# The first block of a three-block forward pass: mixers between input tiles, biases through DRAM, output layers by halves

## The chip, the core and the metric

The kernel runs on one core of a Trainium2 chip. The metric is device time in microseconds (us) of one execution; a run's time is that of its execution on the chip, and the median of several runs is given. Five engines work side by side, each through its own list in order: TensorE (PE; its weight loads are PEld), VectorE (DVE), ScalarE (ACT), GpSimd (POOL) and SyncE (SP). They wait for each other on semaphores. A DMA is issued by ScalarE or SyncE and runs beside them.

## What is computed

Three blocks in a row on 256 tokens of width 1024, in float32. Only the first block is touched by the change. It has two layers and a last norm:

```python
def first_block(x, ...):
    h = x
    for layer in range(DEPTH):
        hn = rmsnorm(h, norm_gain[layer])
        if layer % 2 == 0:
            h = h + even_layer(hn, ..., rel_bias)
        else:
            h = h + odd_layer(hn, ..., rel_bias)
    return rmsnorm(h, final_gain)

def even_layer(hn, w_in, ...):
    proj = hn @ w_in                                  # 1024 x 2832
    aq, ak, av, a_down, a_gate, bq, bk, bv, b_gate = split_cols(proj, EVEN_SPLITS)
    log_a = jax.nn.log_sigmoid((a_down @ gla_w_up + gla_b_up)) / GLA_TAU
    oa = gla_chunked(...)                             # linear attention, 4 heads
    oa = rmsnorm(oa, gla_gain) * jax.nn.silu(a_gate)
    ob = swa_attention(..., sinks, rel_bias) * jax.nn.silu(b_gate)   # 8 heads
    return jnp.concatenate([oa, ob], axis=-1) @ w_out

def odd_layer(hn, w_in, w_out, rel_bias):
    cq, ck, cv, c_gate = split_cols(hn @ w_in, ODD_SPLITS)           # 1024 x 2560
    oc = moba_attention(..., rel_bias)                # at 256 tokens: causal, 8 heads
    return (oc * jax.nn.silu(c_gate)) @ w_out
```

Both attentions add a bias that depends on the distance of query and key alone (`rel_bias` by bucket of distance), so a head's 256 by 256 bias is one vector, shifted by one place in each row.

## The kernel before

**Chunks.** All large weights come as one stream of chunks of 1 MB, 128 rows by 2048 columns, that SP loads by halves into a ring of three slots (L202). ScalarE casts each half to `high` (L227), VectorE subtracts to get `low` (L236), and TensorE makes three matmuls for each product, high by high, low by high and high by low (`times`, L251 to L253). A chunk is 256 output columns by all eight k tiles, so for two tiles of 128 tokens TensorE does 48 matmuls of 256 columns. ScalarE and VectorE split two chunks ahead.

**The even layer** is a row of stages. Norm; 12 input chunks (`linear_pe`); then the bias vectors (two matmuls, `bias_vectors_pe`, stored to DRAM by `bias_vectors_act`, L953); the linear attention (`gla_pe` and its twins); the bias tiles (`load_bias_act` loads them from DRAM with one place of shift per partition, rows in reverse order, and eight matmuls with a flip matrix put the rows right, L986); the heads turned (L679); the sliding-window attention over eight heads in a pipeline of three steps (`attend_pe`: scores L748, transposes L760, weighing L775); the result turned (L349) and split into `xT`; four output chunks, whose results VectorE adds to `h` (L313).

**The odd layer** is the same with 10 input chunks and one attention; its bias loads stand ahead of its norm on ScalarE, its flips ahead of its input chunks.

**The second block's mixer** is already written in the other manner, with helpers that the change takes over: `chunk_pe` (one input chunk, with a call between its two token tiles), `step_pe` with `exp_act`, `spread_act`, `mask_dve`, `out_dve` (one step of an attention: scores of head s, weighing of s-2, transposes of s-1), `Jobs` (heads to be turned), `half_pe` and `half_dve` (an output chunk that holds half of the rows and 512 columns, in two parts).

The order is written out by hand, engine by engine, in `block1_pe`, `block1_act` and `block1_dve`; each engine runs its list in order, so a wait holds whatever stands behind it.

Of the kernel before, what the change touches and what calls it, by code (L numbers as in the profile page):

```python
# [13 lines left out]
P = 128  # L14
# [22 lines left out]
N_IN1, N_OUT, N_ODD, N_IN2, N_CIN, N_IN3 = 12, 4, 10, 12, 8, 10  # L37
# [9 lines left out]
def layout(*fields):  # L47
# [9 lines left out]
    ("ident", P), ("flip", P), ("tri", P), ("same", P), ("half", 2), ("tril", P), ("causal", P + SEQ),  # L57
# [37 lines left out]
class Flow:  # L95
# [19 lines left out]
    "counted diff ends evac expd exped exps ffn_added final_done final_loaded first flip_a flip_v flipped gated "  # L115
    "gated_mm gla_done gla_made gla_scored half_made heads_a heads_turned heads_v idx_added idx_made index_roped "
    "kd_made kept ki_copied ki_turned kr_copied kr_turned kv_added left logged masked masked_l meta_loaded mixed "
    "mla_roped normed ones_set out_stored outed p_loaded params parts_high parts_low plain pool_roped pos_loaded "
    "probs_turned prod prod_out qk_roped reduced relu_made root route_made routed router_loaded row_loaded scored "
    "silus small_made small_out soft spatial_done spatial_loaded spread squared states stored summed topped "  # L120
    "turned var_made var_sq weighed wsn_ready xs_made z_made z_read").split()


class Kernel:


    def __init__(self, nc, args, out):
# [23 lines left out]
        self.u = nc.dram_tensor("bias_vectors", [2, 8, 512], F32).ap()  # L151
# [519 lines left out]
def heads_pe(T, k, jobs):  # L671

    for n, (sources, dst) in enumerate(jobs):
        if n >= 4:
            T.e.wait_ge(*T.next(k.s["heads_a" if n % 2 else "heads_v"]))
        at = 0
        for src, rows in sources:
            width = src.shape[-1]
            ins = T.e.transpose(k.ps[0:width, n % 4, at:at + rows], src, k.const("ident", rows)[:, 0:rows])  # L679
            at += rows  # L680
        T.tell(ins, k.s["heads_turned"])
    left = len(jobs) - 4 if len(jobs) > 4 else 0
    T.next(k.s["heads_v"], (len(jobs) + 1) // 2 - (left + 1) // 2)
    T.next(k.s["heads_a"], len(jobs) // 2 - left // 2)


# [5 lines left out]


def head_copy(k, n, sources, dst):
    rows = sum(r for _, r in sources)
    return dst, k.ps[0:sources[0][0].shape[-1], n % 4, 0:rows]


def heads_act(A, k, jobs):
    for n, (sources, dst) in enumerate(jobs):  # L700
        turned = A.next(k.s["heads_turned"])
        if n % 2:
            A.e.wait_ge(*turned)
            A.tell(A.e.copy(*head_copy(k, n, sources, dst)), k.s["heads_a"])


def heads_dve(V, k, jobs):
    for n, (sources, dst) in enumerate(jobs):
        turned = V.next(k.s["heads_turned"])
        if n % 2 == 0:  # L710
            V.e.wait_ge(*turned)
            V.tell(V.e.tensor_copy(*head_copy(k, n, sources, dst)), k.s["heads_v"])
# [13 lines left out]
class Attention:  # L726


    def __init__(self, heads, nk, q, kk, values, blocks, scale, bias, out, dv, sink=None, gate=None):
        self.heads, self.nk, self.q, self.kk, self.values, self.blocks = heads, nk, q, kk, values, blocks  # L730
        self.scale, self.bias, self.out, self.dv, self.sink, self.gate = scale, bias, out, dv, sink, gate
        self.whole = [b for b in range(len(blocks)) if blocks[b][1] == P]
        self.keys = [nk - P, nk]


# [4 lines left out]
def attend_pe(T, k, a):  # L740

    ps, ident = k.ps, k.const("ident")

    def scores(h):
        if h >= 2:
            T.e.wait_ge(*T.next(k.s["masked_l"]))
        for t in range(NT):
            ins = T.e.matmul(ps[:, 2 * (h % 2) + t, 0:a.keys[t]], a.q(h, t), a.kk(h)[:, 0:a.keys[t]],  # L748
                             start=True, stop=True)
        T.tell(ins, k.s["scored"])  # L750

    def transpose(h):
        bank = 4 + 2 * (h % 2)
        T.e.wait_ge(*T.next(k.s["soft"]))
        if h >= 2:
            T.e.wait_ge(*T.next(k.s["outed"]))
        for t in range(NT):
            for n, b in enumerate(a.whole[:t + 1]):
                col = a.blocks[b][0]
                ins = T.e.transpose(ps[:, bank, (t * NT + n) * P:(t * NT + n + 1) * P],  # L760
                                    k.logit[:, h % 2, t, col:col + P], ident)
            for col, rows in a.blocks:
                if rows < P:
                    ins = T.e.transpose(ps[0:rows, bank + 1, t * P:(t + 1) * P],
                                        k.logit[:, h % 2, t, col:col + rows], ident)
        T.tell(ins, k.s["probs_turned"])

    def weigh(h):
        bank = 5 + 2 * (h % 2)
        T.e.wait_ge(*T.next(k.s["spread"]))  # L770
# [8 lines left out]
    for s in range(a.heads + 2):  # L779
        if s < a.heads:  # L780
            scores(s)
        if 0 <= s - 1 < a.heads:
            transpose(s - 1)
# [223 lines left out]

class Gla:

# [2057 lines left out]
```

## Time and profile before

| | us |
|---|---|
| median of 3 runs (2247.12 to 2253.76) | 2251.35 |
| the profiled execution | 2250.94 |
| its span on the core | 2249.5 |

| engine | busy us | share |
|---|---|---|
| TensorE | 2010.8 | 89% |
| VectorE | 1420.9 | 63% |
| ScalarE | 1213.0 | 54% |

The span is the time from the first to the last instruction; the run's time is a little longer. Busy shares are means over stages of different kinds. The granted clock (PEclk) is a share of TensorE's full 2.4 GHz: 1.00 is that, 0.50 is 1.2 GHz. Times in the views are counted from the start of the span. In a timeline row stand start, length, engine, line, operation, tiles out<-in, count, and in brackets the idle time before it and what ended it.

### The profile page before, as it was taken

What the parts mean: (1) busy time and instruction counts of PE and PEld (TensorE: products, weight loads), DVE (VectorE), ACT (ScalarE), POOL (GpSimd) and SP (SyncE); (2) the same over time, 40 slices, a digit from 0 to 9 for tenths busy, and PEclk for the clock granted to TensorE, in tenths of its full rate; (3) what the DMA queues carried; (4) which work ended last, traced back from release to release, by engine and by line L of the source; (5) the groups of instructions that cost most, each with busy time, mean ns of one, the idle gap of its engine ahead of it and who ended that gap; (6) DMA issues with size and microseconds to landing.
All of it is one profiled execution on the core that took longest, in us unless ns stands there. A gap on an engine that the chain in (4) does not pass through costs nothing.

```text
span 2249.5 us, 38929 instructions
## 1 busy us (share of the span) xinstructions
PE 2010.8 (89%) x13655; PEld 1802.6 (80%) x13655; DVE 1420.9 (63%) x2187; ACT 1213.0 (54%) x1975; POOL 30.5 (1%) x60
## 2 busy tenths in 40 slices
PE   6878987979997896999999999999999668998997
PEld 6747877969996786888888888889886557867996
DVE  4344455575454475888888888888885445654444
ACT  4434454444434454777777777777774344444443
POOL 0000000000000000000000000000000010400000
PEclk9867998989998997999999999999999779998999
DMA  6413323444553452989898989898997323223552
GB/s 232 132 38 100 126 86 108 132 134 150 185 176 128 144 166 65 346 312 346 309 348 314 347 315 349 311 340 316 334 339 254 100 85 113 76 65 126 183 185 85
DMA packets 128192, 450.07 MB, mean 200 GB/s; under 512 B 15095, under 2 KB 19720, under 8 KB 128106
## 3 DMA queue, kind: packets, MB, share of 16 engines
q1 hardware_dynamic: 120096, 437.31, 56.3%
q10 hardware_dynamic: 8010, 11.59, 1.6%
q8 instruction: 57, 0.93, 0.2%
q14 instruction: 29, 0.24, 0.0%
HBM read 447.77 MB, written 1.08 MB: 200 GB/s over the span
## 4 chain that ended last, share of the span: by engine, by line
PE 66%; DVE 14%; ACT 9%; issue 8%; DMA 2%; ACTq 1%; DVEq 0%; SPq 0%
PE ps L251 19%; PE ps L252 18%; PE ps L253 18%; DVE low L236 4%; ACT high L227 4%; DMA ring<-in_stream 2%; DVE xT_low L374 2%; PE ps L1398 1%; ACT work L410 1%; PE ps L2167 1%; PE ps L349 1%; DVE work L581 1%; PE ps L2131 1%; PE ps L1383 1%; DVE smallT_low L586 1%
## 5 line engine op out<-in xcount | busy, mean ns | idle before, releaser
L236 DVE TENSOR_TENSOR low<-ring,high 128x1024 fp32r<-128x1024 f32 x834 | 986.3, 1221 | 332.7 <-ACT high L227 329.5
L251 PE MATMUL ps<-high,xT_high 128*128 128x256 f32 (+1 forms) x3336 | 974.3, 292 | 30.5 <-DVE xT_low L374 17.9
L252 PE MATMUL ps<-low,xT_high 128*128 128x256 f32 (+1 forms) x3336 | 960.2, 288 | 0.0
L253 PE MATMUL ps<-high,xT_low 128*128 128x256 f32 (+1 forms) x3336 | 956.7, 287 | 0.0
L227 ACT CAST high<-ring 128x1024 fp32r<-128x1024 f32 x834 | 841.3, 1053 | 200.9 <-PE ps L253 188.3
L251 PEld LDWEIGHTS ps<-high,xT_high 128*128 128x128 f32 x3336 | 636.5, 191 | 49.1 <-DVE xT_low L374 19.9
L252 PEld LDWEIGHTS ps<-low,xT_high 128*128 128x128 f32 x3336 | 635.7, 191 | 9.5
L253 PEld LDWEIGHTS ps<-high,xT_low 128*128 128x128 f32 x3336 | 635.7, 191 | 5.7
L251 PE MATMUL ps<-high,smallT_high 128*128 128x512 f32 (+2 forms) x582 | 242.3, 416 | 13.0 <-DVE smallT_low L586 7.7
L253 PE MATMUL ps<-high,smallT_low 128*128 128x512 f32 (+2 forms) x582 | 225.0, 387 | 0.0
L252 PE MATMUL ps<-low,smallT_high 128*128 128x512 f32 (+2 forms) x582 | 224.3, 385 | 0.0
L546 ACT ACTIVATE work<-ps 128x128 f32<-128x128 f32 (+1 forms) x220 | 65.9, 299 | 274.6 <-PE ps L253 274.3
L251 PEld LDWEIGHTS ps<-high,smallT_high 128*128 128x128 f32 (+1 forms) x582 | 110.0, 189 | 64.0 <-DVE smallT_low L586 46.3
L581 DVE TENSOR_TENSOR work<-ps,work 128x128 f32<-128x128 f32 (+1 forms) x220 | 68.4, 311 | 123.0 <-ACT work L546 123.0
L349 PE MATMUL ps<-consts,work 128*128 128x128 f32 x160 | 37.4, 413 | 103.3 <-DVE work L461 99.6
L253 PEld LDWEIGHTS ps<-high,smallT_low 128*128 128x128 f32 (+1 forms) x582 | 109.8, 189 | 23.7
L252 PEld LDWEIGHTS ps<-low,smallT_high 128*128 128x128 f32 (+1 forms) x582 | 110.4, 190 | 15.4
L349 PEld LDWEIGHTS ps<-consts,work 128*128 128x128 f32 x160 | 31.1, 220 | 109.7 <-issue 90.6
L586 DVE TENSOR_TENSOR smallT_low<-ps,smallT_high 128x128 fp32r<-128x128 f32 (+1 forms) x220 | 68.5, 311 | 6.4 <-ACT smallT_high L550 5.4
L504 PE MATMUL ps<-consts,work 128*128 128x128 f32 x264 | 65.2, 274 | 7.9 <-DVE work L581 7.9
L550 ACT CAST smallT_high<-ps 128x128 fp32r<-128x128 f32 (+1 forms) x220 | 62.8, 285 | 13.5 <-PE ps L504 7.2
L398 ACT ACT_TABLE_LOAD x13 | 16.7, 1283 | 74.3 <-issue 45.6
(327 smaller groups left out, 1231.2 us busy)
## 6 DMA issues: line engine op xcount, KB each, us to landing
ring<-in_stream SPq DMA_DIRECT2D x834, 512.0 KB, 5.5
wide<-in_wide_rows ACTq DMA_DIRECT2D x5, 512.0 KB, 3.7
wide<-bias_vectors ACTq DMA_DIRECT2D x2, 1024.0 KB, 5.6
h<-in_x ACTq DMA_DIRECT2D x1, 1024.0 KB, 4.9
mix<-bias_vectors ACTq DMA_DIRECT2D x4, 256.0 KB, 6.3
logit<-bias_vectors ACTq DMA_DIRECT2D x2, 512.0 KB, 7.2
out<-h ACTq DMA_DIRECT2D x1, 1024.0 KB, 4.0
consts<-in_consts ACTq DMA_DIRECT2D x1, 997.0 KB, 6.6
```

The source lines that it names most:

```text
L227: A.e.copy(k.high[:, slot, cols], k.ring[:, slot, cols]).then_inc(flow.high_made, 1)
L236: V.e.tensor_tensor(k.low[:, slot, cols], k.ring[:, slot, cols], k.high[:, slot, cols].bitcast(F32), ALU.subtract).then_inc(flow.split, 1)
L251: T.e.matmul(out, x[0], w[0], start=start, stop=False, **more)
L252: T.e.matmul(out, x[0], w[1], start=False, stop=False, **more)
L253: return T.e.matmul(out, x[1], w[0], start=False, stop=stop, **more)
L349: ins = T.e.transpose(k.ps[0:P, at + b % 4, col:col + rows], src(t, rows)[:, kt * P:(kt + 1) * P], k.const("ident", rows)[:, 0:rows])
L374: ins = V.e.scalar_tensor_tensor(low[:, kt, 0:width], k.ps[:, at + b % 4, n * width:(n + 1) * width], g, high[:, kt, 0:width].bitcast(F32) ...
L504: ins = T.e.transpose(ps[:, 6 + f, t * P:(t + 1) * P], act[:, f, t, :], ident)
L546: A.e.activation(silu[:, f, 0:nt, :], hidden[:, f, 0:nt, 0, :], ACT.Silu).then_inc(flow.silu, 1)
L550: A.e.copy(high[:, f, 0:n], ps[:, 6 + f, 0:n]).then_inc(flow.act_high, 1)
L581: V.e.tensor_tensor(act[:, f, 0:nt, :], hidden[:, f, 0:nt, 1, :], silu[:, f, 0:nt, :], ALU.mult).then_inc(flow.acted, 1)
L586: V.e.tensor_tensor(low[:, f, 0:n], ps[:, 6 + f, 0:n], high[:, f, 0:n].bitcast(F32), ALU.subtract).then_inc(flow.act_low, 1)
```

## The change

- The even layer's 16 columns of `a_down` leave the stream (11 input chunks, not 12) and come as an input of their own, `gla_down`. TensorE multiplies them ahead of chunk 0 (`down_pe`); the gate's two matmuls follow chunk 0.
- The linear attention stands between the tiles of chunks 2 to 6. Its heads lie in pairs in 128 rows. Silu is done as the input columns are copied from PSUM (`evac_act`).
- The sliding-window attention begins behind chunk 10's second tile; its steps 2 to 9 stand between the halves of the first half of the output layer's rows. The odd attention stands between the tiles of chunks 6 to 9 and goes on between output halves.
- Output layers go by halves of their rows: the first four k tiles are multiplied while the attention still makes the second four.
- The bias vectors are made first of all and stored to DRAM 128 times each; a load with a row pitch of one place less gives every row its own shift, in the right order. The flip matrix and its matmuls are gone; the second bias load stands behind the odd layer's norm.
- With both outputs of an attention in one PSUM bank (`one_bank`), the weighing of a head waits for the output before it.
- The functions of the old manner are removed: `heads_pe`, `Attention`, `attend_*`, `bias_tiles_*`, `Gla`, `gla_*`, `swa_of`, `moba_of`.

The core of the diff:

```diff
-N_IN1, N_OUT, N_ODD, N_IN2, N_CIN, N_IN3 = 12, 4, 10, 12, 8, 10
+N_IN1, N_OUT, N_ODD, N_IN2, N_CIN, N_IN3 = 11, 4, 10, 12, 8, 10
...
-        self.u = nc.dram_tensor("bias_vectors", [2, 8, 512], F32).ap()
+        self.u = nc.dram_tensor("bias_rows", [2, 8, P, 512], F32).ap()
...
 def bias_vectors_act(A, k):
     A.e.wait_ge(*A.next(k.s["bias_made"]))
     A.step(A.e.copy(k.mix[0:8, 0, 0:1024], k.ps[0:8, 6:8, :].rearrange("p b w -> p (b w)")))
     A.join()
     for kind in range(2):
-        A.e.dma_start(k.u[kind], k.mix[0:8, 0, kind * 512:(kind + 1) * 512]).then_inc(k.s["stored"], 16)
+        A.e.dma_start(k.u[kind], k.mix[0:8, 0, kind * 512:(kind + 1) * 512].unsqueeze(1).to_broadcast([8, P, 512])
+                      ).then_inc(k.s["stored"], 16)
...
 def load_bias_act(A, k, kind):
     A.e.wait_ge(k.s["stored"], 32)
+    for t in range(NT):
+        src = bass.AP(tensor=k.u.tensor, offset=kind * 8 * P * 512 + 255 - t * P,
+                      ap=[[511, P], [P * 512, 8], [1, (t + 1) * P]])
+        A.e.dma_start(bias_of(k)[:, :, t * P:(2 * t + 1) * P], src).then_inc(k.s["bias_loaded"], 16)
...
@@ step_pe
         T.e.wait_ge(*T.next(k.s["spread"]))
+        if h and a.one_bank:
+            T.e.wait_ge(*T.next(k.s["outed"]))
...
+def even_pe(T, k):
+    g = Even(k)
+    a = g.swa(k)
+    down_pe(T, k, g)
+    ...
+    def after2(t):
+        if t == 0:
+            sums_pe(T, k, g)
+    chunk_pe(T, k, 2, TWO, after2)
+    ...
+    for n in range(7):
+        half_pe(T, k, n // 2, n % 2)
+        if n < 6:
+            step_pe(T, k, a, 2 + n)
+    step_pe(T, k, a, 8)
+    step_pe(T, k, a, 9)
+    half_pe(T, k, 3, 1)
+    attended(T, k)
+    turn_pe(T, k, lambda t, rows: k.mix[:, t, 512:1024], TWO, 4, at=5)
...
+def even_act(A, k):
+    ...
+    start_stream(A, k)
+    bias_vectors_act(A, k)
+    A.e.wait_ge(*A.next(s["cleared"]))
+    A.e.wait_ge(*A.next(s["down_made"]))
+    A.tell(A.e.copy(g.downT[0:16, :], k.ps[0:16, 2, 0:SEQ]), s["down_ready"])
+    split_high_next(A, k, 2)
+    evac_act(A, k, g.pr, 0)
+    load_bias_act(A, k, 1)
+    A.e.wait_ge(*A.next(s["z_made"]))
+    A.tell(A.e.activation(g.t1, g.z, ACT.Abs), s["z_read"])
+    ...
+    for n in range(2, 10):
+        exp_act(A, k, a, n)
+        spread_act(A, k, a, n)
+        if 2 <= n < 6:
+            split_high_next(A, k, 13 + (n - 2) // 2, (n % 2,))
...
+def even_dve(V, k):
+    ...
+    for n in range(2, 10):
+        mask_dve(V, k, a, n)
+        if n in (4, 6, 8):
+            half_dve(V, k, n // 2 - 2)
+        if 2 <= n < 6:
+            split_low_next(V, k, 13 + (n - 2) // 2, (n % 2,))
+        out_dve(V, k, a, n)
...
@@ block1_act
     norm_act(A, k, k.h_tile, TWO, D, "norm1", k.xT)
+    load_bias_act(A, k, 0)
+    odd_act(A, k)
```

What the change does to the lists of the engines, at three places. ScalarE in the even layer, from the small weight's cast to the gate's logarithm, after the change (`bias_rows` is the store in DRAM, `work<-ps 16x256` the copy of the 16 columns, L1034 the copy of an input chunk from PSUM, L1310 to L1314 the gate; in brackets the semaphores that a row waits for):

```order
L985 COPY mix<-ps 8x1024 [waits bias_made]
L988 DMA bias_rows<-mix 1024x1x512 [waits act_steps]
L988 DMA bias_rows<-mix 1024x1x512
L1305 COPY work<-ps 16x256 [waits down_made,cleared]
L227 CAST high<-ring 128x1024 [waits chunk_landed2_0]
L227 CAST high<-ring 128x1024 [waits chunk_landed2_1]
L1034 COPY proj<-ps 128x2x256 [waits chunk_used]
L1001 DMA work<-bias_rows 128x8x128 [waits stored]
L1001 DMA work<-bias_rows 128x8x256
L1310 ACTIVATE wide<-ps 128x512 [waits z_made]
L1312 ACT_TABLE_LOAD
L1312 ACTIVATE wide<-wide 128x512 [waits z_read]
```

Before, the bias copy and its stores stood behind the last input chunk, and the load that waits for them behind the gate and the Silu; now the wait for the store stands ahead of the gate, behind the copy of chunk 0.

TensorE in chunk 2 after the change, where its first token tile ends (L253 is the last matmul of that tile, L1184 to L1187 the sums over the gates, L251 the second tile):

```order
L251 MATMUL ps<-high,xT_high 128x256
L252 MATMUL ps<-low,xT_high 128x256
L253 MATMUL ps<-high,xT_low 128x256
L1184 MATMUL ps<-work,consts 128x256 [waits gated]
L1185 MATMUL ps<-work,consts 128x256
L1187 MATMUL ps<-consts,work 128x2 x2
```

The sums, which stood behind all twelve chunks, now hold the second tile of chunk 2 and all chunks behind it until the gates are there.

VectorE in one of the steps 2 to 5 of the sliding-window attention after the change (L898 to L908 mask, maximum and sink, L236 a half chunk of the output layer, L921 to L931 the output of the head two steps back):

```order
L898 SCALAR_TENSOR_TENSOR logit<-ps,work 128x384 [waits probs_turned,scored]
L902 TENSOR_REDUCE small<-logit 128x1 [waits masked_l]
L902 TENSOR_REDUCE small<-logit 128x1
L906 TENSOR_SCALAR small<-small,rows 128x2 [waits dve_steps]
L908 TENSOR_SCALAR small<-small 128x2 [waits dve_steps]
L236 TENSOR_TENSOR low<-ring,high 128x1024 [waits chunk_high_made]
L921 TENSOR_TENSOR small<-small 128x2 [waits soft]
L923 RECIPROCAL small<-small 128x2 [waits dve_steps]
L927 TENSOR_TENSOR mix<-ps,small 128x2x64 [waits dve_steps,weighed]
L931 TENSOR_TENSOR mix<-mix,proj 128x2x64 [waits dve_steps]
```

Before, no chunk was split within the attention; now a half chunk's subtraction stands between a step's mask and its output, and on ScalarE the cast that it waits for stands behind the step's exponentials and copy.

## Rows read from the trace of the kernel before

**Rows 1.** Busy time by stretch of the first block (the view's own columns).

```profile
core 0: us, PE busy (x) PEld busy (x) DVE busy (x) ACT busy (x) POOL busy (x), PEclk, DMA share, GB/s
...
21.90:92.70 70.80, 70.75 (x576) 70.58 (x576) 30.41 (x26) 29.43 (x36) 0.00 (x0) 1.00 0.61 200
92.70:157.90 65.20, 43.29 (x167) 25.70 (x166) 23.56 (x44) 20.71 (x29) 0.00 (x0) 0.63 0.14 42
157.90:188.70 30.80, 26.40 (x105) 21.12 (x105) 19.45 (x80) 13.74 (x58) 0.00 (x0) 0.58 0.00 1
...
219.00:243.00 24.00, 12.44 (x33) 6.88 (x33) 8.53 (x20) 9.60 (x20) 0.00 (x0) 0.72 0.33 103
243.00:300.30 57.30, 57.27 (x480) 57.06 (x480) 23.60 (x20) 24.08 (x29) 0.00 (x0) 1.00 0.54 173
300.30:328.50 28.20, 19.96 (x124) 16.43 (x124) 18.86 (x59) 17.58 (x55) 0.00 (x0) 0.88 0.06 24
...
334.80:357.90 23.10, 22.29 (x180) 22.09 (x179) 9.92 (x11) 6.01 (x6) 0.00 (x0) 0.95 0.50 168
```

**Rows 2.** Busy time by stretch of the second block's mixer.

```profile
376.80:467.80 91.00, 90.67 (x720) 86.60 (x720) 57.95 (x118) 47.02 (x92) 0.00 (x0) 0.98 0.40 128
...
474.10:498.10 24.00, 23.92 (x96) 18.98 (x96) 16.11 (x18) 7.06 (x7) 0.00 (x0) 0.94 0.54 181
```

**Rows 3.** DMA issues of the whole run: KB each, us from issue to landing.

```profile
out<-h ACTq DMA_DIRECT2D x1, 1024.0 KB, 4.0
...
bias_vectors<-mix ACTq DMA_DIRECT2D x2, 16.0 KB
```

**Rows 4.** ScalarE's timeline at the bias stores: start and length in us first.

```profile
96.33 0.63 ACTq L953 DMA_DIRECT2D bias_vectors<-mix  x2
```

**Rows 5.** The timeline around the first tile.

```profile
15.88 3.44 DVE L374 SCALAR_TENSOR_TENSOR xT_low<-ps,cols,xT_high 128x256 fp32r<-128x256 f32 x8 [2.14 <-ACT xT_high L362]
...
21.95 0.55 PE L251 MATMUL ps<-high,xT_high 128*128 128x256 f32 x1 [4.42 <-DVE low L236]
```

**Rows 6.** DMA traffic from 97.08 to 97.80 us: the two bias stores alone.

```profile
DMA packets 32, 0.03 MB, mean 46 GB/s; under 512 B 16, under 2 KB 16, under 8 KB 32
```

**Rows 7.** DMA traffic from 1815.76 to 1816.19 us: the meta token load alone.

```profile
DMA packets 32, 0.07 MB, mean 153 GB/s; under 512 B 16, under 2 KB 16, under 8 KB 32
```

**Rows 8.** ScalarE's timeline in that mixer.

```profile
418.44 0.46 ACT L1441 COPY probT<-ps 128x384 f32<-128x384 f32 x1
...
419.27 1.05 ACT L227 CAST high<-ring 128x1024 fp32r<-128x1024 f32 x1
```

**Rows 9.** Busy time by stretch, within the linear attention and the second norm.

```profile
97.30:103.00 5.70, 0.00 (x0) 0.00 (x0) 1.81 (x3) 4.42 (x5) 0.00 (x0) 0.58 0.02 5
103.00:109.00 6.00, 5.97 (x24) 4.21 (x24) 0.00 (x0) 0.00 (x0) 0.00 (x0) 0.50 0.00 0
119.70:125.10 5.40, 5.33 (x40) 4.82 (x40) 1.45 (x5) 3.17 (x3) 0.00 (x0) 0.72 0.96 266
128.20:139.10 10.90, 10.79 (x40) 6.29 (x40) 0.00 (x0) 0.05 (x1) 0.00 (x0) 0.50 0.01 2
221.20:233.40 12.20, 3.56 (x16) 3.28 (x16) 5.77 (x16) 7.15 (x15) 0.00 (x0) 0.58 0.51 157
```

**Rows 10.** VectorE's timeline in that mixer.

```profile
416.31 0.56 DVE L1456 SCALAR_TENSOR_TENSOR logit<-ps,consts 128x384 f32<-128x384 f32 x1 [1.55 <-PE ps L1383]
...
417.43 1.22 DVE L236 TENSOR_TENSOR low<-ring,high 128x1024 fp32r<-128x1024 f32 x1
```

**Rows 11.** VectorE's timeline of one sliding-window head.

```profile
168.51 0.23 DVE L848 TENSOR_SCALAR small<-small,rows 128x2 f32<-128x2 f32 x1
...
169.63 0.29 DVE L867 TENSOR_TENSOR mix<-mix,proj 128x128 f32<-128x128 f32 x1
```

**Rows 12.** ScalarE's timeline of one sliding-window head.

```profile
165.14 0.40 ACT L802 ACTIVATE logit<-logit,small 128x128 f32<-128x128 f32 x1 [1.27 <-DVE small L850]
...
166.03 0.28 ACT L805 ACTIVATE small<-small,rows 128x2 f32<-128x2 f32 x1
```

More of the change, by code:

```diff
@@ L723, in key_columns @@
     return ([(src(NT)[0:META], META)] + [(src(t), P) for t in range(NT)], dst)
[L726 to L733, printed above, removed]
@@ new lines, in set_up_dve, with start_stream, bias_vectors_pe @@
+def set_up_dve(V, k):
+    e = Even(k)
+    V.e.memset(k.small[0:1, 216:217], 1.0)
+    V.tell(V.e.memset(k.small[0:33, 192:200], NEG), k.s["masked"])
+    V.e.memset(e.downT, 1.0)
+    V.tell(V.e.memset(e.attT, 0.0), k.s["cleared"])
+    V.e.wait_ge(k.s["first"], 48)
+def start_stream(X, k):
+    for c in range(AHEAD):
+        if X.e is k.nc.scalar:
+            split_high(X, k, k.main, X.chunk + c)
+        else:
+            split_low(X, k, k.main, X.chunk + c)
+def bias_vectors_pe(T, k):
+    bucket = k.logit[0:33, :, :, :].rearrange("p a t k -> p a (t k)")
+    T.e.wait_ge(k.s["params"], 96)
+    for kind in range(2):
+        ins = T.e.matmul(k.ps[0:8, 6 + kind, :], k.small[0:33, 192:200], bucket[:, kind, 0:512], start=True, stop=True)
+    T.tell(ins, k.s["bias_made"])
@@ new lines, in sums_pe @@
+def sums_pe(T, k, g):
+    T.e.wait_ge(*T.next(k.s["gated"]))
+    for t in range(NT):
+        T.e.matmul(k.ps[:, 4, t * 256:(t + 1) * 256], k.const("tri"), g.g[:, t, :], start=True, stop=True)
+        T.e.matmul(k.ps[:, 5, t * 256:(t + 1) * 256], k.const("same"), g.g[:, t, :], start=True, stop=True)
+        for pair in range(2):
+            ins = T.e.matmul(k.ps[:, 6, (pair * NT + t) * 2:(pair * NT + t) * 2 + 2],
+                             g.g[:, t, pair * P:(pair + 1) * P], k.const("half"), start=True, stop=True)
+    T.tell(ins, k.s["summed"])
@@ new lines, in gla_out_pe @@
+def gla_out_pe(T, k, g):
+    T.e.wait_ge(*T.next(k.s["kept"]))
+    T.e.wait_ge(*T.next(k.s["states"]))
+    for h in range(4):
+        for t in range(NT):
+            out = g.out(k, h)[:, t * P:(t + 1) * P]
+            T.e.matmul(out, g.attT[:, h, t, :], g.value(t, h), start=True, stop=False, skip_group_check=True)
+            for half in range(2):
+                n, lo = 2 * t + half, 64 * half
+                if n:
+                    ins = T.e.matmul(out[lo:lo + 64, :], g.qeT[rows_of(h), h // 2, n * 64:(n + 1) * 64],
+                                     g.state[rows_of(h), n - 1, h // 2 * P:(h // 2 + 1) * P], start=False,
+                                     stop=(half == 1), skip_group_check=True)
+    T.tell(ins, k.s["gla_made"])
```

973 lines of the change are left out of this document (481 added, 492 removed).

## The prediction

> **What bounds the kernel now.** The page's busy times name TensorE as the fullest engine, but they are averages over stages, so the view to start with is the busy time by stretch, for the first block alone, the only one that the change rewrites. There the reader is to see two kinds of stretch. While weight chunks are multiplied, TensorE is filled: 57.27 of 57.30 us in the odd layer's input [rows 1]. In between it is not: the linear attention, the bias flips and the turned heads (92.7 to 157.9) take 65.2 us with a granted clock of 0.63, the sliding-window attention 30.8 us at 0.58, the second norm with its flips 24.0 us, the odd attention 28.2 us [rows 1]. Those four stretches, 148 us, are chains from engine to engine in which no chunk is multiplied. The mixer of the second block, which is already woven into its input tiles, shows what weaving can give: 12 chunks and 10 attention steps in 91.0 us, with TensorE busy 90.67 of them [rows 2]. Last, the DMA views show the one thing that the change makes much larger, the bias store: two stores of 16 KB [rows 3], issued by ScalarE [rows 4].
>
> The sum goes along TensorE's order in the first block, which ends at 357.9 us [rows 1]. What follows has the same instructions.
>
> **The change, up to the new wait.** Three edits at the start go together. (1) The twelfth input chunk, which held 16 useful columns, is gone; the 16 columns come from 24 matmuls ahead of chunk 0. At 1.2 GHz, where TensorE was at that point, and 0.21 us each (one tile's 24 matmuls take 2.85 us at 2.4 GHz, half of a chunk's 5.7 us [rows 1]) they take 5.1 us. They can start at about 19.8 us, after the last xT_low (15.88 + 3.44) and one small subtraction [rows 5], and the clock rises while they run, so chunk 0 starts at 24.9 us, not 21.95 [rows 5]. (2) The memsets move into the set-up and the bias matmuls ahead of the norm: both lie under the wait for the input; uncovered they would cost some 3 us. (3) Weight columns and head order change on the host, and SP loads one chunk less: nothing here.
>
> TensorE then does chunks 0 and 1, the gate's two matmuls (0.6 us) and the first tile of chunk 2: 24.9 + 2.5 x 5.7 + 0.6 = 39.7 us. There it must have the gates, and these come from ScalarE, which stands behind the store of the biases.
>
> **The store is the largest term.** Before, 32 KB were stored; now every vector is stored 128 times: 2 kinds x 8 heads x 128 rows x 2 KB = 4.19 MB. The source is still eight partitions. The trace has this very form, small: the two old stores left 16 packets below 512 B, eight each [rows 6], where a load of 16 partitions leaves 16 by itself [rows 7]; I read these as one end mark for each DMA engine, so the store runs on eight of the sixteen. It moved 46 GB/s on average in its window [rows 6]. At that rate 4.19 MB take 91 us; this is the upper bound, as the window has the ramp of two short bursts in it. The lower bound is eight engines at the pace that sixteen reach in the output's store: 1 MB in 4.0 us [rows 3], halved, is 131 GB/s and 32 us. I take 80 us (52 GB/s), near the upper end, because only that row has the same source, the same engines and the same packets.
>
> The rows speak of the burst; SBUF — State Buffer of the Trainium skill (Door 1: The DMA port swizzle) gives a reason for the low rate. It says that a transfer is held to 27.2 GB/s for each of the 16 ports that its partitions reach, and partitions 0 to 7 reach two. An estimate from that page is 54 GB/s, 77 us and an end 3 us earlier than mine. The trace does not bear it out everywhere: the load into 16 partitions, four ports and 109 GB/s by the page, averaged 153 GB/s in its short burst [rows 7].
>
> When it ends: ScalarE finishes the norm's parts at about 18.4, one bank ahead of VectorE [rows 5], copies the small weight (0.3), casts two chunks (4 x 1.05 [rows 8]), copies the bias vectors (1.0), and issues at 23.9; the first packets come 0.75 us later (96.33 to 97.08 [rows 4, 6]), at 24.6 us. So the store is done at 104.6 us. ScalarE stands at the wait from about 31 us, after the copy of chunk 0. Behind it in its order are the gate's Abs, Exp and Ln, the cast of chunk 3 and the copy of chunk 1; for these wait VectorE, TensorE, and through the split also SP's stream. After the wait: two DMA issues (0.9 us) and the gate's chain, which took 5.7 us [rows 9]. TensorE gets its gates at 111.2 us, after **71.5 us of idle time**.
>
> **From there to the even layer's last sum: 131 us.** Sums over the gates: 6.0 us at half clock before [rows 9], with half of the small matmuls now, 5.0. The second tile of chunk 2, still partly at half clock: 3.4. Chunks 3 to 10: 8 x 5.7 = 45.6. Between their tiles, at full clock: eight transposes 1.0, the scores and states 3.8 (5.4 at 0.72), the outputs 5.4 (10.9 at half clock) [rows 9], the first head transposes 0.8, step 0's scores 0.9. VectorE's and ScalarE's parts for these, with the table loads that the Silu copies add, are due one to four tiles later and lie under the chunks, where ScalarE is busy 24.08 of 57.30 us [rows 1]; what does not fit there would cost its own length. The bias loads, now 1.5 MB in place of 2, are due only at chunk 10, and in the odd layer at chunk 7. That is 66 us. Then the weave ends: the mask, the exponentials and the last copy stand in one line, with a cast's subtraction and the turned halves behind them, 9 us until step 2's scores.
>
> Steps 2 to 9 of this attention stand between the halves of the **output** layer. For steps 2 to 5 VectorE's order is mask, subtraction of a half chunk, output; and ScalarE casts that half only after its exponentials and copy. So each step is one chain: mask and reductions 1.12 (416.31 to 417.43) [rows 10], sink and output 1.4 (168.51 to 169.92) [rows 11], exponentials 1.17 (165.14 to 166.31) [rows 12], copy 0.46 and cast 1.05 [rows 8], subtraction 1.22 [rows 10]: 6.4, and 6.5 us with the hand-overs. Four of them and one added sum: 26.7. Steps 6 to 9 without casts: 8.6. A last half part 1.5, the turned second half 3, four halves at 2.92 each (23.92 us for 16 parts of two chunk pairs, less the slow start at 474 [rows 2]) 11.7, the last sum 0.7, and 4 for the half clock that the thin stretch will be granted, as the attention before was (0.58 [rows 1]). Total 131; the last sum is at 242.2 us, where it was 219.
>
> **The odd layer: 128.4 us against 138.9 before.** The norm without bias loads ahead of it takes 12.2 [rows 9], and the flips after it are gone: their cover was nothing, so this is a gain of 11.6. Ten chunks 57.3 [rows 1] and 1.5 for a cold clock; head transposes 2.5; ten steps of TensorE work 17.5 (91.0 less 12 chunks and the same transposes [rows 2]); three waits for a head's copy 2.5; one for the last copy of the input 2.5; two for the single output bank, since a step's weighing now waits for the output before it, 4.4; the turned halves 4; eight halves 23.3; the last sum 0.7.
>
> The sum: 242.2 + 128.4 = 370.6 us against 357.9, so +12.7 us. The profiled execution took 2250.94 us, close to the median of 2251.35. **Forecast: 2263 us.** Without the wait TensorE would go on at 39.7: the weave alone is worth about 59 us by this sum.
>
> **Rivals.**
> *The eight engines run at their own pace.* The store takes 32 us by the lower bound, ends at 57 us, and everything after lies 48 us earlier: 2215 us, faster. It decides at a store below 61 us. For it: the meta load [rows 7] shows that few partitions need not mean a low rate. Against it: the store's own row [rows 6].
> *A draw.* The store takes 61 to 75 us, since a long stream has no ramp, and the wait eats what the weave gives: 2251 us. A draw is what lies within 0.3%, 6.8 us, about what a measurement of this kernel can tell from no change.
> *The weave holds less well than I sum it.* Steps 2 to 9 of the even layer are no cheaper than the attention before, and the odd steps wait more: 10 us on top, 2273 us. For it: my chain has seven hand-overs per step.
> *The change doesn't do what it says.* It says "between the tiles of their input layers", and the order puts eight of the ten even steps behind them. My sum has that in it already.
>
> **Chances.** Store over 75 us as forecast 0.43, with the weaker weave 0.06: slower 0.49. Draw 0.17. Faster 0.34: 0.2 for the eight engines' own pace, 0.14 for a store between 35 and 61 us or a cheaper weave. The range goes from 2212 us (the lower bound of the store) to 2277 us (91 us of store give 2274, and a few for the weave).
>
> **What would show it.** Right: the bias rows land some 80 us after their issue; ScalarE's longest idle time ends at its two bias loads, near 104 us; TensorE's ends at the sums over the gates, near 111 us; the even steps come 6.5 us apart four times; chunk 0 of the odd layer follows the even layer's last sum by 12 us. Wrong: a landing of 30 to 60 us moves the end one for one; a gap that ends on chunk data in place of the gates would make it another wait than mine; and even steps at 4 us would give 10 us back.

## The result, and the profile after

| | before | after |
|---|---|---|
| median of 6 runs each, us | 2250.03 (2246.48 to 2253.76) | 2261.62 (2260.00 to 2269.10) |
| the profiled execution, us | 2250.94 | 2269.10 |
| its span, us | 2249.5 | 2267.6 |
| end of the first block in it, us | 357.9 | 375.1 |

The changed kernel is slower: ratio 1.0056, interval 1.0043 to 1.0070, or 11.6 us by the medians. The forecast was 2263 us. The execution that was profiled after the change is the slowest of its six, 7.5 us above their median. Its stretches add up to its own span: 17.2 us more than before in the first block, 0.9 us more in all that follows it. Where the other five executions were shorter no trace shows, since only one was profiled.

The first view to read is again the busy time by stretch (columns as in [rows 1]): the stop at the gate, the stop at the sums, the first stretch after it, the even attention with its output halves, the odd layer's norm, its first seven chunks, its attention, its end.

```profile
24.10:41.60 17.50, 5.92 (x50) 5.75 (x49) 0.21 (x1) 0.55 (x2) 0.00 (x0) 0.79 0.59 138
54.40:119.60 65.20, 0.01 (x1) 0.01 (x1) 1.88 (x4) 5.67 (x7) 0.00 (x0) 0.53 0.49 75
119.60:135.00 15.40, 15.40 (x97) 14.68 (x97) 9.54 (x11) 9.73 (x15) 0.00 (x0) 0.77 0.54 177
190.00:234.00 44.00, 35.65 (x148) 25.74 (x148) 24.91 (x77) 15.11 (x47) 0.00 (x0) 0.77 0.20 67
249.80:261.00 11.20, 3.87 (x17) 3.50 (x18) 5.85 (x17) 6.87 (x15) 0.00 (x0) 0.64 0.12 38
261.00:300.20 39.20, 39.20 (x312) 39.20 (x313) 15.19 (x13) 18.73 (x23) 0.00 (x0) 0.93 0.60 197
300.20:361.40 61.20, 52.00 (x358) 46.83 (x356) 36.60 (x76) 27.41 (x66) 0.00 (x0) 0.97 0.31 98
361.40:375.10 13.70, 13.00 (x48) 10.05 (x48) 7.21 (x8) 2.61 (x3) 0.00 (x0) 0.88 0.50 164
```

The row to stop at is the second: in 65.2 us TensorE executes one matmul, ScalarE is busy 5.67 us, VectorE 1.88, and these two only in the last 7 us, from 112.5 on. Until then no compute engine works; all of them wait. The DMA share of that stretch is 0.49, about half of the engines busy without a break, and yet only 75 GB/s, the fast loads of its last 7 us included. Who waits for whom is in TensorE's waits from 20 to 130 us:

```profile
PE ps L1184 <- DVE work L1385: 65.3, 1, 65.3
PE ps L1177 <- ACT work L1305: 11.6, 1, 11.6
PE ps L251 <- DVE smallT_low L1373: 2.2, 1, 2.2
```

The first row is the sums over the gates (L1184) behind VectorE's gates (L1385). VectorE is only the messenger; ScalarE's timeline, the counterpart of [rows 4], names the cause:

```profile
23.41 17.54 ACTq L988 DMA_DIRECT2D bias_rows<-mix  x2
41.05 0.36 ACT L1305 COPY work<-ps 16x256 f32<-16x256 f32 x1 [17.67 <-issue]
...
43.22 0.57 ACT L1034 COPY proj<-ps 128x512 f32<-128x512 f32 x1
112.78 1.04 ACTq L1001 DMA_DIRECT2D work<-bias_rows  x2
113.87 0.60 ACT L1310 ACTIVATE wide<-ps 128x512 f32<-128x512 f32 x1 [70.08 <-issue]
```

Three things stand there. The two stores are issued at 23.4 us. The second issue does not return at once: both together hold ScalarE for 17.5 us, and the copy of the 16 columns, for which TensorE waits at the gate (the 11.6 us above), comes only at 41.05. And from 43.8 to 112.8 us ScalarE stands before the bias load of L1001, that is, at the wait for the store. The traffic between 68 and 108 us, where nothing else is moving, is the row that answers to [rows 6]:

```profile
DMA packets 957, 1.95 MB, mean 49 GB/s; under 512 B 7, under 2 KB 7, under 8 KB 957
...
q10 hardware_dynamic: 957, 1.95, 46.1%
```

The second row is ScalarE's queue: packets, MB, and the time that its packets took as a share of sixteen engines. 46% is that of eight engines that are hardly ever idle. So the store moved 49 GB/s on eight engines. By the single packets of the trace the first began at 27.9 us, 4.5 us after the issue, and the last ended at 112.4 us, 89 us after the issue. The two layers end with VectorE's last additions to `h`:

```profile
249.13 0.69 DVE L1071 TENSOR_TENSOR h<-h,ps 128x512 f32<-128x512 f32 x1 [1.48 <-PE ps L253]
...
374.45 0.69 DVE L1071 TENSOR_TENSOR h<-h,ps 128x512 f32<-128x512 f32 x1 [1.48 <-PE ps L253]
```

The even layer's last sum is done at 249.8 us (219 before), and the odd layer takes 125.3 us (138.9 before).

### The profile page after: what moved, and what is told of

Its sections match the earlier page's. It is cut to its first block, busy times and chain, and to the rows that moved or that the text cites. A ratio compares the mean times of both kernels' runs of the same rounds, so it can differ in the third digit from the quotient of the medians.

```text
span 2267.6 us, 38249 instructions
## 1 busy us (share of the span) xinstructions
PE 1978.8 (87%) x13379; PEld 1771.6 (78%) x13379; DVE 1414.4 (62%) x2163; ACT 1199.5 (53%) x1946; POOL 30.5 (1%) x60
## 4 chain that ended last, share of the span: by engine, by line
PE 61%; DVE 14%; ACT 9%; issue 8%; DMA 3%; another core or an unknown queue 3%; ACTq 2%; DVEq 0%; SPq 0%
PE ps L251 18%; PE ps L252 17%; PE ps L253 17%; DVE low L236 5%; ACT high L227 5%; DMA ring<-in_stream 3%; PE ps L840 2%; DVE xT_low L374 2%; PE ps L2243 1%; ACT work L410 1%; PE ps L823 1%; DVE work L581 1%; PE ps L349 1%; PE ps L2207 1%
## 5 line engine op out<-in xcount | busy, mean ns | idle before, releaser
L236 DVE TENSOR_TENSOR low<-ring,high 128x1024 fp32r<-128x1024 f32 x832 | 984.7, 1222 | 331.8 <-ACT high L227 328.6
L251 PE MATMUL ps<-high,xT_high 128*128 128x256 f32 (+1 forms) x3256 | 965.0, 296 | 27.0 <-DVE xT_low L374 19.5
L252 PE MATMUL ps<-low,xT_high 128*128 128x256 f32 (+1 forms) x3256 | 948.2, 291 | 0.0
L253 PE MATMUL ps<-high,xT_low 128*128 128x256 f32 (+1 forms) x3256 | 944.5, 290 | 0.0
L251 PEld LDWEIGHTS ps<-high,xT_high 128*128 128x128 f32 x3256 | 623.2, 191 | 49.2 <-DVE xT_low L374 22.2
L252 PEld LDWEIGHTS ps<-low,xT_high 128*128 128x128 f32 x3256 | 623.1, 191 | 12.4
L253 PEld LDWEIGHTS ps<-high,xT_low 128*128 128x128 f32 x3256 | 622.6, 191 | 9.6
L251 PE MATMUL ps<-high,smallT_high 128*128 128x512 f32 (+2 forms) x582 | 242.3, 416 | 12.7 <-DVE smallT_low L586 7.0
L253 PE MATMUL ps<-high,smallT_low 128*128 128x512 f32 (+2 forms) x582 | 225.0, 387 | 0.0
L251 PEld LDWEIGHTS ps<-high,smallT_high 128*128 128x128 f32 (+1 forms) x582 | 110.0, 189 | 63.6 <-DVE smallT_low L586 46.0
L581 DVE TENSOR_TENSOR work<-ps,work 128x128 f32<-128x128 f32 (+1 forms) x220 | 68.6, 312 | 124.1 <-ACT work L546 124.1
L253 PEld LDWEIGHTS ps<-high,smallT_low 128*128 128x128 f32 (+1 forms) x582 | 109.8, 189 | 23.7
L252 PEld LDWEIGHTS ps<-low,smallT_high 128*128 128x128 f32 (+1 forms) x582 | 110.4, 190 | 15.5
L869 ACT ACTIVATE logit<-logit,small 128x128 f32<-128x128 f32 (+1 forms) x80 | 36.2, 454 | 104.2 <-DVE small L902 76.4
L504 PE MATMUL ps<-consts,work 128*128 128x128 f32 x264 | 65.2, 274 | 7.8 <-DVE work L581 7.8
L550 ACT CAST smallT_high<-ps 128x128 fp32r<-128x128 f32 (+1 forms) x220 | 62.8, 286 | 11.6 <-PE ps L504 7.2
```

Source lines behind the costliest of these rows:

```text
L236: V.e.tensor_tensor(k.low[:, slot, cols], k.ring[:, slot, cols], k.high[:, slot, cols].bitcast(F32), ALU.subtract).then_inc(flow.split, 1)
L251: T.e.matmul(out, x[0], w[0], start=start, stop=False, **more)
L252: T.e.matmul(out, x[0], w[1], start=False, stop=False, **more)
L253: return T.e.matmul(out, x[1], w[0], start=False, stop=stop, **more)
L504: ins = T.e.transpose(ps[:, 6 + f, t * P:(t + 1) * P], act[:, f, t, :], ident)
L550: A.e.copy(high[:, f, 0:n], ps[:, 6 + f, 0:n]).then_inc(flow.act_high, 1)
```

## The experiments

The theory at this point: the store is slow because of its eight neighbouring source partitions, and its wait stands where everything queues behind it. Against it stand two others: that the DMA engines are simply shared with the weight stream, so that without the wait the stream would be late instead, and that the writing of 4.19 MB in 2 KB pieces is slow in itself. (In the edits below set-up lines that only prepare a source are in part left out.)

### 1. The wait moved behind chunk 9 (e1_late_load)

```diff
 bias_vectors_act
-    A.step(A.e.copy(k.mix[0:8, 0, 0:1024], ...))
+    source = k.probT[0:8, :, :, :].rearrange("p b n w -> p (b n w)")
+    A.step(A.e.copy(source, ...))
 even_act
     evac_act(A, k, g.pr, 0)
-    load_bias_act(A, k, 1)
...
     evac_act(A, k, g.pr, 9)
+    load_bias_act(A, k, 1)
```

> The load of the bias tiles, with its wait for the store, moves on ScalarE from behind the copy of chunk 0 to behind the copy of chunk 9; the biases are stored from probT, which is free until then. If the wait on the store is what TensorE stands for (65.3 us of idle time at the sums over the gates), that time goes almost whole: 2261.6 - 65 = about 2197 us, up to 2205 if the store ends a few us after chunk 9. The 11.6 us at the gate's first matmul, which come from ScalarE's 17.5 us inside the two store issues, stay. Rival, the shared DMA engines: the input chunks are late while the store runs, since on the eight engines a 4 KB packet of the stream (0.196 us) takes turns with a 2 KB packet of the store (0.286 us): 16 such pairs per chunk are 7.7 us in place of 5.7, 2 us on each of some nine chunks, about 2215 us, and TensorE's waits name the split. Rival, the wait was hidden by another one: no change, 2262 us.

Measured: 2205.0 us (ratio to before 0.9805, 0.9781 to 0.9829), 56.6 us less than the changed kernel. TensorE's waits from 20 to 250 us, the first three:

```profile
PE ps L1178 <- ACT work L1306: 13.3, 1, 13.3
PE ps L823 <- DMA work<-bias_rows: 9.3, 1, 9.3
PE ps L851 <- DVE mix L931: 6.6, 4, 2.4
```

The 65.3 us are gone. What took their place is 9.3 us at the first scores, which wait for the bias load itself, since the store ended only at 115.5 us; 65.3 - 9.3 = 56. (The two profiled spans differ by 63.8 us; 7.5 of that is what the changed kernel's profiled execution lies above its median.) ScalarE waited 11.6 us in all for weight chunks, eight times, while store and stream shared engines, but no wait of TensorE for a split half exists. The wait was the cause; the sharing is real and was covered here. The gate's stop remained, as expected (13.3 us).

### 2. The same bytes from 128 partitions (e2_wide_store)

```diff
+    # VectorE, set-up: the table's 8 columns, each 16 times
+    V.tell(V.e.tensor_copy(k.probT[0:33, 0, 0, :]..., k.small[0:33, 192:200].unsqueeze(2).to_broadcast([33, 8, 16])), ...)
-        A.e.dma_start(k.u[kind], k.mix[0:8, 0, ...].unsqueeze(1).to_broadcast([8, P, 512])
+        A.e.dma_start(k.u[kind].rearrange("h (r q) w -> (h r) q w", q=8),
+                      k.mix[:, 0, ...].unsqueeze(1).to_broadcast([P, 8, 512])
```

> The bias vectors are made on 128 partitions (16 rows for each head, the table repeated 16 times ahead of the matmul) and each partition stores its row 8 times; bytes, packets and the place of the wait stay. If the store is slow because its source is eight partitions and eight engines carry it: sixteen engines at the same 286 ns per 2 KB packet move 115 GB/s, 4.19 MB take 37 us, TensorE's idle time shrinks by some 47 us: 2214 us; if the packets get shorter too (84 ns as in the bucket loads), the store takes 11 to 20 us and nearly all of it goes: about 2197 us or less. Rival, the writing side or the packet size sets the rate: the store takes its 89 us again and the time stays at 2262 us.

Measured: 2194.1 us (0.9744, 0.9728 to 0.9760). All but four of the store's 2048 packets took 84 ns, where most took 304 to 315 in the changed kernel, and it lasted 15.5 us from first packet to last, done at 45.1 us. The traffic from 36 to 44 us, where q1 is the weight stream's queue:

```profile
DMA packets 1576, 3.22 MB, mean 403 GB/s; under 512 B 42, under 2 KB 42, under 8 KB 1576
...
q10 hardware_dynamic: 1519, 3.06, 98.2%
q1 hardware_dynamic: 57, 0.16, 5.1%
```

The store's own 3.06 MB in 8 us are 383 GB/s. The writing side takes nearly eight times what the changed kernel gave it, so it was not the limit. The issues took ScalarE 2.07 us in place of 17.54, and the gate's stop vanished with them. Of TensorE's waits from 20 to 250 us, 11.9 us at the sums remain:

```profile
PE ps L1189 <- DVE work L1390: 11.9, 1, 11.9
```

### 3. Half of the bytes ahead of the wait (e3_half_store)

```diff
-    for kind in range(2):
-        A.e.dma_start(k.u[kind], ...)
+    store_bias_act(A, k, 1)
...
     load_bias_act(A, k, 1)          # waits for 16, not 32
+    store_bias_act(A, k, 0)
```

> Only the biases of the even layer (half of the bytes) are stored ahead of the wait, which is for them alone; the odd layer's are stored behind the load. If the wait scales with bytes: the store lasts 42 us from its first packet, is done at about 70 us, the gates come some 43 us earlier: 2219 us; ScalarE's long second issue is gone with it, and so is the 11.6 us gap of TensorE. Rival, a fixed cost that does not depend on the bytes: 2255 us or more.

Measured: 2234.1 us (0.9918, 0.9902 to 0.9935). The store of 2.1 MB ended near 70 us, and the stops at gate and sums together fell from 76.9 to 38.3 us, half. So the wait scales with the bytes. But the time fell by 27.5 us by the medians (34.1 by the two profiled spans), less than the 38.6, and the run missed its expectation by 15 us. TensorE's waits from 20 to 250 us show a new one in the second row, and ScalarE's from 76 to 120 us where it comes from:

```profile
PE ps L1193 <- DVE work L1395: 38.3, 1, 38.3
...
PE ps L1225 <- DVE work L1422: 5.4, 1, 5.4
```

```profile
ACT high L227 <- DMA ring<-in_stream: 15.1, 6, 6.1
```

The second store now runs while TensorE multiplies. ScalarE waited six times, 15.1 us, for weight chunks, and 5.4 us of it reached TensorE through VectorE, whose work for the linear attention stands behind the splits. This is the sharing that the first run had covered; here it cost a part of the gain. With it the profiled spans agree (38.6 - 5.4 = 33.2 for 34.1); the medians give 6.6 us less than the spans, about what the changed kernel's profiled execution lies above its median.

### 4. Eight and sixteen partitions, placed differently (e5_spread8, e6_close16, e9_step4)

Speed came with 128 partitions, but these changed two things: how many partitions are read, and how many DMA engines carry the store (eight or sixteen). Three runs take these apart; all keep the wait where the change put it. The edits, in the store's source:

```diff
 e5_spread8: partitions 0, 16, ... 112
+    k.mix[0:P:16, 0, ...].unsqueeze(1).to_broadcast([8, P, 512])
 e6_close16: partitions 0 to 15, two for each head
+    k.mix[0:16, 0, ...].unsqueeze(1).to_broadcast([16, 64, 512])
 e9_step4: partitions 0, 4, ... 28
+    k.mix[0:32:4, 0, ...].unsqueeze(1).to_broadcast([8, P, 512])
```

> The store has eight source partitions and 128 repeats as in the changed kernel, but the partitions are 0, 16, 32 to 112 in place of 0 to 7; place of the wait, bytes and packets stay. If it is neighbouring partitions that slow the packets (286 ns, against 84 ns with 128 partitions), the packets become 84 ns, eight engines move 195 GB/s, the store takes 21.5 us and ends near 51 us, 6 us behind that of e2_wide_store: 2200 us, and ScalarE's second issue takes some 2 us. If eight partitions as such are slow (each gives 6 GB/s) or the eight engines are, the packets stay at about 286 ns and the time at 2262 us. [...]

> The store has sixteen neighbouring source partitions (0 to 15, two for each head, 64 repeats each), so that sixteen engines carry it; place of the wait, bytes and packets stay. If neighbouring partitions are what limits, twice the partitions give about twice the rate of the changed kernel, 95 to 109 GB/s, with packets still near 300 ns: the store takes 38 to 44 us, ends at 67 to 74 us, 2216 to 2223 us. If eight engines were the limit, sixteen run free: packets of 84 ns, an end near 46 us, 2195 us. If the repeats of one row are what is slow: 64 in place of 128 repeats, somewhere between, with packets between 84 and 286 ns. By the Trainium skill, SBUF — State Buffer, section Door 1, these partitions reach four ports and 109 GB/s: the first.

> The source is eight partitions again, carried by eight engines with 128 repeats, now partitions 0, 4, 8 to 28 (e5_spread8 had 0, 16 to 112, the changed kernel 0 to 7). So far: 0 to 7 gave packets of 311 ns, 0 to 112 by 16 gave 163 ns, 0 to 15 on sixteen engines 310 ns. If it is groups of partitions that share a way out, and the distance of 16 fell on half as many groups as the distance of 4 does, the packets fall to about 84 ns: 4.19 MB at 195 GB/s, 21.5 us from the first packet, done near 50 us, 2199 us. If eight engines, or one partition for each engine, are the limit that e5_spread8 showed, the packets stay at 163 ns and the time at 2222 us. If plain distance between partitions counts, a distance of 4 is worse than one of 16: packets above 163 ns, over 2222 us. [...]

Measured: 2222.2 us (0.9885, 0.9869 to 0.9902), 2220.9 us (0.9888, 0.9867 to 0.9909) and 2207.3 us (0.9797, 0.9776 to 0.9817). The traffic of each in a stretch in which the store is nearly alone, e5_spread8 from 52 to 68 us:

```profile
DMA packets 760, 1.56 MB, mean 97 GB/s; under 512 B 0, under 2 KB 0, under 8 KB 760
...
q10 hardware_dynamic: 760, 1.56, 48.3%
```

e6_close16 in the same stretch:

```profile
DMA packets 764, 1.56 MB, mean 98 GB/s; under 512 B 1, under 2 KB 1, under 8 KB 764
...
q10 hardware_dynamic: 764, 1.56, 92.3%
```

e9_step4 from 44 to 50 us:

```profile
DMA packets 607, 1.23 MB, mean 204 GB/s; under 512 B 9, under 2 KB 9, under 8 KB 607
...
q10 hardware_dynamic: 599, 1.22, 52.3%
```

The queue's share tells how many engines are at work: about half of sixteen in the changed kernel, in e5_spread8 and in e9_step4, nearly all in e6_close16. Eight engines carry 49, 97 or 204 GB/s, and only which eight partitions they read differs. So the number of engines did not hold the changed kernel at 49, and neither did the number of partitions: eight of them gave what sixteen neighbours gave. Nor is it the 128 repeats of a row, which e9_step4 has too, or plain distance, since a step of 4 was twice as fast as a step of 16. What fits all five is groups that share a way out. By the table in the Trainium skill, SBUF — State Buffer, section Door 1: The DMA port swizzle, partitions 0 to 7 reach two ports, 0 to 112 by 16 four, 0 to 15 four, 0 to 28 by 4 eight, and all 128 sixteen. The five rates divided by these are 24.5, 24.3, 24.5, 25.5 and (383 GB/s, the store alone) 23.9 GB/s, where the page gives 27.2; the measured 24 to 25.5 decide. e5_spread8 met neither of its two cases, packets of 84 or of 286 ns: the share and the count of its rows give 163 ns for one, as a step of 16 reaches four ports and not eight. One thing the five runs can't tell apart: with as many ports as engines (e9_step4 and e2_wide_store) a 2 KB packet takes 84 ns, about the shortest that any of these stores shows, which is 24 GB/s for each engine as well as for each port. That the ports hold the rate is shown where engines share them, at 49, 97 and 98 GB/s.

e9_step4 was 8 us above its expectation, for two reasons that its trace shows: its store ended at 54.4 us, as it shared engines with the stream before, and TensorE stopped 5.6 us at the gate, as ScalarE was held by the issues. ScalarE's timeline of e9_step4 and then of e6_close16:

```profile
23.89 9.99 ACTq L992 DMA_DIRECT2D bias_rows<-mix  x2
```

```profile
24.00 1.39 ACTq L992 DMA_DIRECT2D bias_rows<-mix  x2
```

### 5. The casts of the even steps (e4_cast_first)

```diff
     for n in range(2, 10):
+        if 2 <= n < 6:
+            split_high_next(A, k, 13 + (n - 2) // 2, (n % 2,))
         exp_act(A, k, a, n)
         spread_act(A, k, a, n)
-        if 2 <= n < 6:
-            split_high_next(A, k, 13 + (n - 2) // 2, (n % 2,))
```

> In steps 2 to 5 of the even layer's attention ScalarE casts its half chunk ahead of the step's exponentials. If the steps are the one chain of the prediction (mask, sink, exponentials, copy, cast, subtraction), the cast's 1.05 us leaves it four times: 4 us less, 2257 us, and up to 9 us less (2252 us) if the subtraction then also lies beside the exponentials. Rival, the steps are set by TensorE or by VectorE alone: no change, 2262 us. The 65 us of waiting stay either way.

Measured: 2258.2 us (1.0036, 1.0022 to 1.0051), 3.5 us below the changed kernel, near the 4 us expected. The ranges (2252.9 to 2260.8 here, 2260.0 to 2269.1 there) hardly overlap, but the intervals of the two ratios do, so the size is not settled by this run; it was repeated on a base with less scatter below.

### 6. Both causes removed, and then the casts (e7_wide_late, e8_wide_late_cast)

e7_wide_late is e2_wide_store with this on top:

```diff
     evac_act(A, k, g.pr, 0)
-    load_bias_act(A, k, 1)
...
     evac_act(A, k, g.pr, 3)
+    load_bias_act(A, k, 1)
```

> The store from 128 partitions and, on top of it, the bias load with its wait moved on ScalarE from behind the copy of chunk 0 to behind the copy of chunk 3, where the store has been done for long. TensorE's last 11.9 us at the sums over the gates go: 2194 - 12 = 2182 us. Rival, the store and the stream collide: the chunks 2 to 4 are late by up to 5 us between 30 and 46 us, since ScalarE now casts them while the store runs: 2187 us.

> e7_wide_late with the casts of steps 2 to 5 ahead of the exponentials. With the store's own scatter gone, this tells what the chain of those steps is worth: from last sum to last sum e4_cast_first showed 8.9 us less in its profile, 3.5 us in its median. If the profile's figure holds: 2182 - 9 = 2173 us; if the median's: 2178 us; if the chain is not what sets the steps: no change against e7_wide_late.

Measured: 2180.5 us (0.9700, 0.9684 to 0.9716) and 2172.7 us (0.9662, 0.9648 to 0.9675), which beats both kernels. Busy time by stretch of e7_wide_late, from the first chunk to the sums and from there on:

```profile
24.10:40.10 16.00, 16.00 (x131) 15.37 (x129) 7.70 (x9) 11.26 (x14) 0.00 (x0) 1.00 0.93 345
40.10:55.50 15.40, 15.40 (x127) 15.19 (x126) 8.70 (x11) 9.97 (x16) 0.00 (x0) 1.00 0.89 319
```

TensorE reaches the sums at 40.1 us without a stop, and ScalarE waits for no chunk between 24 and 120 us, so the rival's collision did not come. It then does 127 matmuls in 15.4 us at a granted clock of 1.00, where the changed kernel did 97 at 0.77 after its idle stretch. From the sums to the last sum of the even layer e7_wide_late takes 123.6 us (40.1 to 163.75), the changed kernel 130.2.

For the casts, the scores of steps 2 to 7 on TensorE (L823) in the changed kernel:

```profile
194.52 1.09 PE L823 MATMUL ps<-proj 64*128 64x128 f32 x4
198.07 0.92 PE L823 MATMUL ps<-proj 64*128 64x128 f32 x4
205.41 0.92 PE L823 MATMUL ps<-proj 64*128 64x128 f32 x4
211.94 0.92 PE L823 MATMUL ps<-proj 64*128 64x128 f32 x4
218.88 0.92 PE L823 MATMUL ps<-proj 64*128 64x128 f32 x4
224.98 1.21 PE L823 MATMUL ps<-proj 64*128 64x128 f32 x4
```

and in e8_wide_late_cast:

```profile
111.88 0.92 PE L823 MATMUL ps<-proj 64*128 64x128 f32 x4
115.25 0.92 PE L823 MATMUL ps<-proj 64*128 64x128 f32 x4
118.67 0.92 PE L823 MATMUL ps<-proj 64*128 64x128 f32 x4
122.35 0.92 PE L823 MATMUL ps<-proj 64*128 64x128 f32 x4
129.19 0.92 PE L823 MATMUL ps<-proj 64*128 64x128 f32 x4
132.56 0.92 PE L823 MATMUL ps<-proj 64*128 64x128 f32 x4
```

Four steps come 7.3, 6.5, 6.9 and 6.1 us apart in the first. In the second, all but one come 3.4 to 3.7 apart. The exception, 6.8, is where the cast for the next chunk waits 2.7 us until TensorE has left the slot. In e7_wide_late, the base of this run, the same five distances are 5.7, 4.4, 7.3, 5.4 and 6.4, 29.2 us together where e8_wide_late_cast has 20.7. The casts' place cost 7.8 us of the whole (2180.5 - 2172.7), more than the casts' own 4.2: the subtraction that waits for a cast now runs beside the exponentials (from 114.42 and from 114.54 us in step 3).

## Why the prediction was right, and where its steps were off

The sign, the place and the cause were right, and the forecast lay 1.4 us from the median. Not every term came out; the steps against the profiled execution, in us from the start of the span:

| step | predicted | measured |
|---|---|---|
| chunk 0 starts | 24.9 | 24.1 |
| first packet of the store | 24.6 | 27.9 |
| sums reached if nothing waited | 39.7 | 40.1 (e7_wide_late) |
| store done | 104.6 | 112.4 |
| gates at TensorE | 111.2 | 119.6 |
| TensorE idle by then | 71.5 | 76.9 (65.3 + 11.6) |
| sums to the even layer's last sum | 131 | 130.2 |
| odd layer | 128.4 | 125.3 |
| end of the first block | 370.6 | 375.1 |

**The store** was done 7.8 us late, for two reasons. Its length was put at 80 us (52 GB/s) and was 84.5 from first packet to last: 4.5 us. Its first packet was put 0.75 us behind the issue, from the two stores of 16 KB, and came 4.5 us behind it; as the issue was 0.5 us earlier than summed, that is the other 3.3 us. For the rate the upper bound, 46 GB/s from the two small stores [rows 6], was the better row; its objection, that the window holds two ramps, was worth only 3 GB/s. The rival row, the meta load with 153 GB/s from sixteen partitions [rows 7], is no guide: sixteen neighbours in a long stream gave 98. The estimate from the Trainium skill, SBUF — State Buffer, section Door 1: The DMA port swizzle, 77 us, was 7.5 us short of the 84.5: it takes 27.2 GB/s for each of the two ports, and this store moved 24.5.

**The small matmuls ahead of chunk 0** were put at half clock, rising while they run. They did the opposite: the first stand 0.12 us apart at a granted clock of 1.00, the later ones 0.21 us at 0.50 (1.2 GHz), and they took 4.3 us for the 5.1 summed.

**ScalarE in the issue** was missed. The step said that ScalarE stands at the wait "from about 31 us, after the copy of chunk 0". It stood in the second store's issue until 40.95 and made that copy at 43.2. This cost nothing on top, because the same engine then waited for the same store; with the wait moved away it does cost (13.3 us in e1_late_load).

**After the wait** the even layer agreed to a microsecond, the four steps of the chain included (26.9 us measured for 4 x 6.5). **The odd layer** was 3.1 us shorter than summed. The waits of TensorE in it from 249 to 376 us show which term: the one for the output before, from the single bank, was put at 4.4 and took 2.5; the heads' copies were put at 2.5 and took 1.7 in two rows, 2.4 with a third that the view puts to no releaser; the last copy of the input 2.2 for 2.5.

```profile
PE ps L840 <- DVE mix L931: 2.5, 2, 2.1
PE ps L744 <- ACT proj L1034: 2.2, 1, 2.2
PE ps L823 <- DVE work L775: 0.9, 1, 0.9
PE ps L823 <- ACT work L767: 0.8, 1, 0.8
PE ps L823 <- issue: 0.7, 1, 0.7
```

Of the 3.1 us, 1.9 are the single bank and 1.2 the norm, 11.0 us (249.8 to 260.8) for 12.2. The 125.3 us are the longest of all traces: in the nine edited kernels, whose odd layer is the same, it took 120.9 to 124.1. In e4_cast_first, with the same waits, its first seven chunks had a granted clock of 1.00, not 0.93, and it took 122.4, so there the 1.5 us summed for a cold clock were not paid either. With the single bank and the norm that names 4.6 of the 6.0 us by which the sum was too long there.

The errors, +8.4 at the gates, -0.8 in the even layer behind them and -3.1 in the odd layer, leave the 4.5 us at the block's end, and the profiled execution lay 7.5 us above the median of the six. Against that execution the forecast was 6 us short; that it meets the median so closely is partly luck.

**The weave's own worth** was put at 59 us. e7_wide_late has the weave without the wait, and gives 2248.4 - 2180.5 = 67.9 us by the medians of its chip. Its first block ends at 286.2 us, 71.7 before the old one's and 13 earlier than the sum without its wait (370.6 - 71.5 = 299.1): 7.4 of these lie between the sums and the even layer's last sum (123.6 for 131) and 6.0 in the odd layer (122.4 for 128.4). In the even layer the sum had priced the start partly at half clock; the granted clock there was 0.77 in the changed kernel and 1.00 in e7_wide_late, and the way to the first head transposes took 14.6 and 11.1 us. The odd layer was shorter in the changed kernel too.

**The rivals.** Eight engines at their own pace (32 us) did not come; e9_step4 shows that eight engines can do it, from other partitions. The draw needed a store of 61 to 75 us. That the weave holds less well was wrong.

## What to carry to other kernels

The rate of a large store depended on which partitions it read, not only on its bytes: eight partitions next to each other were the slowest of the five sources tried, and making the same rows on all 128 partitions first (here the same two matmuls, with repeated columns) took the store from 84.5 to 15.5 us. Put the wait for a transfer where its data is needed, not where the engine next has time: ScalarE stood at this one 70 us while TensorE needed something else from it. And when a cast stands behind a step's exponentials, ask whether another engine waits for it; in front of them it was free here but for one step.

## What the runs showed of the hardware that was not expected

- Issuing is not always short. Two stores of 1024 packets each held the issuing engine for 17.5, 11.2 and 10.0 us when eight engines carried them (49, 97 and 204 GB/s), and for 1.4 to 2.1 us when sixteen did, also where these moved only 98 GB/s. The one that is long is the second (16.7 of the 17.5 us). In e3_half_store, which issues it when the first has landed, it took 1.05 us, so the length belongs to a first store that is still under way; what exactly the issue waits for, no trace here shows.
- The first packet of a store of 1024 packets began 4.0 to 5.7 us after its issue in all ten traces with such stores; the old stores of 16 KB began after 0.75 us.
- After TensorE's 65 us of idle time its granted clock was 0.77 of full over the next 15.4 us (a mean of 1.2 and 2.4 GHz), and 1.00 in the same place without the stop: 3.5 us more from the sums to the first head transposes (14.6 against 11.1). A stop of 11.9 us did nearly the same: in e2_wide_store the 15.4 us behind it have 0.80.
- A store from few partitions also slows the weight stream that shares its engines: in e3_half_store ScalarE lost 15.1 us in six waits for chunks between 76 and 120 us, where e7_wide_late, with its store from 128 partitions, has no such wait.
